# Input projection weights loaded as fp32 halves and cast on chip, with the engines' calls reordered

## What was changed

The four groups of `w_in` go over SyncE's queue in fp32, each in two halves of 512 KB, into two staging areas: the place that `w_o` takes later, and the arena behind `ya`. VectorE casts the first half of each group to bf16 and ScalarE the second. Groups come in the order 1, 0, 2, 3, and each area is used twice. `w_o` stays on GpSimd's queue and waits for casts of group 2 (its place was a staging area). The waits of tiles 4 to 7 of `x` are gone. All five lists of calls and the ring of banks have a new order throughout the first part of the program.

```diff
-X_BEHIND = {4: 0, 5: 0, 6: 2, 7: 2}
+WIN_ORDER = (1, 0, 2, 3)
+WIN_STAGE = {1: 0, 0: 1, 2: 0, 3: 1}
...
+    wf = [wo_area.bitcast(F32).rearrange("p (h a b) -> p h a b", h=2, a=4) for wo_area in (r48[:, 8 * 2048:12 * 2048],)]
+    wf.append(arena[:, YAB // 4:YAB // 4 + 4096].rearrange("p (h a b) -> p h a b", h=2, a=4))
...
-        if t in X_BEHIND:
-
-            sp.wait_ge(m_win[X_BEHIND[t]], 16)
...
+    def win_no(k):
+
+        return WIN_ORDER.index(k) + 1
+
+    def sp_win(k, h):
+
+        if win_no(k) > 2:
+            was = WIN_ORDER[[WIN_STAGE[g] for g in WIN_ORDER].index(WIN_STAGE[k])]
+            if h == 0:
+                sp.wait_ge(v_wc, win_no(was))
+            else:
+                sp.wait_ge(a_wc, win_no(was))
+        sp.dma_start(out=wf[WIN_STAGE[k]][:, h, :, :],
+                     in_=win_d[:, k, 4 * h:4 * h + 4, :]).then_inc(m_wf[2 * WIN_STAGE[k] + h], 16)
...
     def sp_a():
-        sp_cst()
         sp_gpre()
         sp_load(0)
         sp_load(1)
         sp_load(2)
         sp_load(3)
+        sp_win(1, 0)
+        sp_win(1, 1)
         sp_load(4)
+        sp_cst()
+        sp_win(0, 0)
+        sp_win(0, 1)
         sp_load(5)
         sp_load(6)
         sp_load(7)
         sp_load(8)
+        sp_win(2, 0)
+        sp_win(3, 0)
+        sp_win(2, 1)
+        sp_win(3, 1)
+        sp_gains()
...
-    def pool_win(k):
-        if k == 1:
-
-            pool.wait_ge(m_x[1], 16)
-        pool.dma_start(out=win_sb[:, k, :, :], in_=win_d[:, k, :, :]).then_inc(m_win[k], 16)
-
     def pool_wo(k2):
+        if k2 == 0:
+            pool.wait_ge(v_wc, win_no(2))
+        else:
+            pool.wait_ge(a_wc, win_no(2))
...
     def pe_a():
+        pe_c1()
         pe_norm(1, 0)
+        pe_c2()
         pe_norm(1, 1)
         pe_norm(1, 2)
         pe_norm(1, 3)
         pe_xa(0, 0)
-        pe_c1()
         pe_xa(0, 1)
-        pe_c2()
...
+    def act_wc(k):
+
+        act.wait_ge(m_wf[2 * WIN_STAGE[k] + 1], 16 * (1 if win_no(k) <= 2 else 2))
+        act.activation(out=win_sb[:, k, 4:8, :], in_=wf[WIN_STAGE[k]][:, 1, :, :], func=AF.Copy).then_inc(a_wc, 1)
...
+    def dve_wc(k):
+
+        dve.wait_ge(m_wf[2 * WIN_STAGE[k]], 16 * (1 if win_no(k) <= 2 else 2))
+        dve.tensor_copy(out=win_sb[:, k, 0:4, :], in_=wf[WIN_STAGE[k]][:, 0, :, :]).then_inc(v_wc, 1)
...
+        else:
+            dve.wait_ge(v_wc, 4)
+            dve.wait_ge(a_wc, 4)
         dve.tensor_tensor(out=yb[:, hd, 0:N], in0=bank("u", k, hd)[:, 0:N], in1=tb[hd % 2][:, 0:N], op=ALU.mult).then_inc(v_yb, 1)
```

More of the change, by code:

```diff
@@ L223, in _build @@
     m_ya = [S("m_ya%d" % n) for n in range(2)]
-    m_win = [S("m_win%d" % k) for k in range(4)]
+    m_wf = [S("m_wf%d" % k) for k in range(4)]
+    v_wc, a_wc = S("v_wc"), S("a_wc")
     m_wo = [S("m_wo%d" % k) for k in range(2)]
@@ L340, in sp_a @@
         sp_load(11)
-        sp_gains()
         sp_load(12)
         sp_load(13)
-        sp_load(14)
         sp_store(0)
         sp_store(1)
+        sp_load(14)
+        sp_load(15)
+        sp_load(16)
         sp_store(2)
         sp_store(3)
-        sp_load(15)
         sp_store(4)
@@ L352, in sp_a @@
         sp_store(6)
-        sp_load(16)
         sp_store(7)
         sp_store(8)
+        sp_gvb()
+        sp_h2(8)
         sp_store(9)
-        sp_store(10)
-        sp_h2(8)
-        sp_gvb()
         sp_h2(9)
         sp_h2(10)
+        sp_store(10)
         sp_store(11)
+        sp_store(12)
         sp_vns()
         sp_h2(11)
-        sp_store(12)
+        sp_h2(12)
         sp_store(13)
-        sp_h2(12)
+        sp_store(14)
         sp_h2(13)
+        sp_store(15)
         sp_h2(14)
+        sp_store(16)
         sp_h2(15)
         sp_h2(16)
-        sp_store(14)
-        sp_store(15)
-        sp_store(16)
     def sp_program():
@@ L547, in pool_a @@
         pool_tp(0, 2)
+        pool_wri()
+        pool_tp(0, 3)
+        pool_wo(1)
         pool_wo(0)
-        pool_tp(0, 3)
         pool_tp(1, 0)
@@ L571, in pool_a @@
         pool_acc(2, 1)
+        pool_wup_first(0)
+        pool_wup_first(1)
+        pool_vs()
         pool_acc(2, 2)
@@ L575, in pool_a @@
         pool_tp(4, 2)
-        pool_wup_first(0)
-        pool_wup_first(1)
-        pool_vs()
         pool_tp(4, 3)
+        pool_vs2()
         pool_acc(2, 3)
-        pool_vs2()
+        pool_acc(3, 0)
+        pool_unit(0, 0, 0)
+        pool_unit(0, 0, 1)
+        pool_unit(0, 0, 2)
         pool_wup_first(2)
         pool_wup(0, 3)
[L584 to L587, removed]
         pool_acc(3, 1)
@@ L605, in pool_a @@
         pool_unit(0, 4, 1)
+        pool_wup(0, 6)
         pool_wup(0, 7)
@@ L669, in pe_v @@
         if t == 0:
-            pe.wait_ge(m_win[0], 16)
+            pe.wait_ge(v_wc, win_no(0))
+            pe.wait_ge(a_wc, win_no(0))
         out = pe_ring("v", k, s)
@@ L781, in pe_a @@
         pe_norm(1, 4)
+        pe_norm(1, 5)
         pe_s(0, 0)
         pe_s(0, 1)
+        pe_s(0, 2)
         pe_u(0, 0)
         pe_u(0, 1)
-        pe_s(0, 2)
+        pe_u(0, 2)
         pe_s(0, 3)
@@ L812, in pe_a @@
         pe_wo(0, 0)
+        pe_g(1, 0)
         pe_ri(1, 0)
+        pe_ri(1, 1)
         pe_norm(1, 8)
-        pe_ri(1, 1)
         pe_u(1, 0)
         pe_u(1, 1)
-        pe_u(1, 2)
         pe_s(1, 2)
+        pe_s(1, 3)
         pe_wo(0, 1)
@@ L827, in pe_a @@
         pe_ri(1, 3)
+        pe_wo(0, 2)
+        pe_norm(1, 10)
+        pe_u(1, 2)
+        pe_norm(1, 11)
         pe_u(1, 3)
[L829 to L832, removed]
         pe_xa(2, 0)
+        pe_norm(2, 0)
         pe_xa(2, 1)
@@ L836, in pe_a @@
         pe_v(2, 1)
+        pe_ss(1, 1)
         pe_v(2, 2)
         pe_v(2, 3)
-        pe_ss(1, 0)
+        pe_norm(2, 1)
         pe_wo(0, 3)
-        pe_norm(2, 0)
         pe_xa(2, 2)
         pe_xa(2, 3)
+        pe_s(2, 0)
+        pe_s(2, 1)
+        pe_ss(1, 0)
         pe_ri(2, 0)
+        pe_u(2, 0)
+        pe_u(2, 1)
+        pe_ri(2, 1)
+        pe_u(2, 2)
+        pe_s(2, 2)
+        pe_norm(2, 2)
+        pe_s(2, 3)
+        pe_wo(1, 0)
+        pe_u(2, 3)
         pe_g(2, 0)
         pe_g(2, 1)
[L847 to L859, removed]
         pe_norm(1, 12)
@@ L862, in pe_a @@
         pe_g(2, 3)
+        pe_wo(1, 1)
         pe_norm(2, 3)
         pe_ri(2, 2)
+        pe_ss(2, 1)
+        pe_norm(1, 13)
         pe_ri(2, 3)
-        pe_ss(2, 1)
-        pe_v(3, 0)
-        pe_norm(1, 13)
         pe_wo(1, 2)
         pe_norm(1, 14)
+        pe_v(3, 0)
         pe_v(3, 1)
@@ L875, in pe_a @@
         pe_wo(1, 3)
+        pe_xa(3, 0)
+        pe_xa(3, 1)
+        pe_ss(2, 0)
         pe_norm(2, 4)
-        pe_xa(3, 0)
-        pe_ss(2, 0)
-        pe_xa(3, 1)
         pe_xa(3, 2)
         pe_xa(3, 3)
+        pe_s(3, 0)
+        pe_s(3, 1)
         pe_wo(2, 0)
+        pe_u(3, 0)
+        pe_ri(3, 0)
+        pe_ri(3, 1)
         pe_norm(2, 5)
+        pe_u(3, 1)
+        pe_norm(2, 6)
+        pe_wo(2, 1)
         pe_g(3, 0)
         pe_g(3, 1)
[L886 to L894, removed]
         pe_g(3, 2)
         pe_g(3, 3)
+        pe_norm(2, 7)
         pe_ri(3, 2)
+        pe_s(3, 2)
+        pe_s(3, 3)
         pe_ri(3, 3)
-        pe_norm(2, 7)
-        pe_s(3, 2)
+        pe_norm(1, 16)
         pe_u(3, 2)
-        pe_s(3, 3)
-        pe_norm(1, 16)
         pe_u(3, 3)
-        pe_xa(4, 0)
         pe_norm(2, 8)
         pe_v(4, 0)
+        pe_wo(2, 2)
+        pe_xa(4, 0)
         pe_xa(4, 1)
         pe_xa(4, 2)
+        pe_xa(4, 3)
         pe_ss(3, 1)
[L911 to L915, removed]
         pe_s(4, 0)
         pe_s(4, 1)
+        pe_wo(2, 3)
+        pe_u(4, 0)
+        pe_ss(3, 0)
         pe_s(4, 2)
+        pe_norm(2, 9)
+        pe_ri(4, 0)
+        pe_u(4, 1)
+        pe_ri(4, 1)
+        pe_u(4, 2)
         pe_s(4, 3)
-        pe_ri(4, 0)
-        pe_ri(4, 1)
-        pe_norm(2, 9)
         pe_g(4, 0)
@@ L925, in pe_a @@
         pe_g(4, 2)
+        pe_u(4, 3)
+        pe_wo(3, 0)
+        pe_ri(4, 2)
         pe_g(4, 3)
-        pe_u(4, 2)
-        pe_u(4, 3)
-        pe_ri(4, 2)
         pe_ri(4, 3)
-        pe_wo(3, 0)
         pe_norm(2, 10)
@@ L937, in pe_a @@
         pe_unit(0, 1, 0)
+        pe_norm(2, 11)
         pe_ss(4, 1)
-        pe_norm(2, 11)
         pe_unit(0, 1, 1)
+        pe_wo(3, 2)
         pe_unit(0, 1, 2)
-        pe_wo(3, 2)
+        pe_norm(2, 12)
+        pe_ss(4, 0)
         pe_unit(0, 2, 0)
-        pe_norm(2, 12)
         pe_unit(0, 2, 1)
-        pe_ss(4, 0)
         pe_wo(3, 3)
         pe_unit(0, 2, 2)
+        pe_unit(0, 3, 0)
         pe_norm(2, 13)
-        pe_unit(0, 3, 0)
+        pe_unit(0, 3, 1)
+        pe_unit(0, 3, 2)
         pe_wo(4, 0)
-        pe_unit(0, 3, 1)
         pe_norm(2, 14)
-        pe_unit(0, 3, 2)
         pe_unit(0, 4, 0)
         pe_unit(0, 4, 1)
+        pe_unit(0, 4, 2)
         pe_norm(2, 15)
-        pe_unit(0, 4, 2)
         pe_unit(0, 5, 0)
@@ L1203, in act_a @@
         act_r1(0, 3)
+        act_wc(1)
+        act_sq1(1, 0)
```

(352 more changed lines are left out.)

77 lines of the change are left out of this document (27 added, 50 removed), and 30 rows, old and new, of the table RING_SEQ.

## The computation

```python
def layer(x, ...):
    hn = rmsnorm(x, g_pre1)
    z = hn @ w_in
    gate_a = z[..., :D_A]
    xa = z[..., D_A:2 * D_A]
    u = z[..., 2 * D_A:2 * D_A + D_B]
    v = z[..., 2 * D_A + D_B:]
    xa_c, new_conv = causal_dwconv(xa, conv_prev, w_conv_a, b_conv_a)
    h, h_last = rg_lru(xa_c, h0, w_r, b_r, w_i, b_i, lam, reset_first)
    ya = rmsnorm(h * jax.nn.gelu(gate_a), g_out_a)
    vn = layernorm(v, g_v, b_v)
    yb = rmsnorm(spatial_gate(u, vn, w_s, b_s), g_out_b)
    mix = jnp.concatenate([ya, yb], axis=-1) @ w_o
    x = x + rmsnorm(mix, g_post1)
    hn2 = rmsnorm(x, g_pre2)
    up = hn2 @ w_up
    upc, new_ffn = causal_dwconv(up, ffn_prev, w_conv_f, b_conv_f)
    f = (jax.nn.gelu(upc[..., :D_FF]) * upc[..., D_FF:]) @ w_down
    x = x + rmsnorm(f, g_post2)
```

## The kernel as it stood

| | before |
|---|---|
| median of 3 runs | 841.48 us (840.8 to 886.95) |
| the profiled execution, its time | 842.36 us |
| its span, slowest core (of 833.8 to 841.3 on the 8 cores) | 841.3 us |
| TensorE busy in the span | 771.6 us (92%) |
| VectorE busy | 575.3 us (68%) |
| ScalarE busy | 517.1 us (61%) |
| GpSimd busy | 241.2 us (29%) |
| GpSimd's DMA queue: MB, share of 16 engines' span | 56.14 MB, 41.0% |
| SyncE's DMA queue: MB, share of 16 engines' span | 25.85 MB, 9.9% |

### Profiler output for the unedited kernel

One profiled execution on the slowest core, in us unless ns is written; L12 is line 12 of the kernel. 1 busy time (PEld: TensorE's weight loads), 2 busy tenths in 40 slices (PEclk: granted clock), 3 DMA queues, 4 the chain that ended last, 5 costly groups with the idle time before them and its releaser, 6 DMA issues.

```text
span 841.3 us, 15771 instructions; the slowest of 8 cores (833.8 to 841.3 us)
## 1 busy us (share of the span) xinstructions
PE 771.6 (92%) x4822; PEld 439.8 (52%) x4822; DVE 575.3 (68%) x1007; ACT 517.1 (61%) x995; POOL 241.2 (29%) x303
## 2 busy tenths in 40 slices
PE   1979899898977987999999999999999999999995
PEld 0334444444444544666666444467777677644442
DVE  3579999999997786888888211178888888821111
ACT  3189898898887898677777211176776766721111
POOL 3200203004031233455554200034444444410000
PEclk9979999999998999999999999999999999999998
DMA  7992253433564767878775663334344343204333
GB/s 184 173 216 66 76 138 90 119 82 102 111 128 103 149 107 121 188 126 138 134 132 101 139 124 51 50 51 71 56 77 68 60 77 65 38 16 67 51 51 50
DMA packets 31747, 83.00 MB, mean 99 GB/s; under 512 B 11952, under 2 KB 12720, under 8 KB 30768
## 3 DMA queue, kind: packets, MB, share of 16 engines
q0 software_dynamic: 15216, 56.14, 41.0%
q1 hardware_dynamic: 16448, 25.85, 9.9%
HBM read 99.67 MB, written 20.62 MB: 143 GB/s over the span
## 4 chain that ended last, share of the span: by engine, by line
PE 70%; DVE 9%; issue 8%; DMA 6%; ACT 5%; POOL 1%; DVEq 0%; ACTq 0%; SPq 0%; POOLq 0%
PE ps L1002 36%; PE ps L1036 21%; PE ps L662 5%; PE ps L742 3%; DMA sb_xio<-x 3%; PE ps L1006 3%; DMA sb_r<-w_in 2%; DMA h<-sb_hn2T 2%; DVE sb_arena L1731 1%; DVE sb_arena L1560 1%; DVE sb_arena L1633 1%; PE ps L673 1%; DVE sb_xio L1739 1%; DVE sb_sm L1583 1%; DVE sb_hn2T L1578 1%
## 5 line engine op out<-in xcount | busy, mean ns | idle before, releaser
L1002 PE MATMUL ps<-sb_hn2T,sb_xio 128*128 128x343 bf16 (+1 forms) x2304 | 350.8, 311 | 5.2 <-DVE sb_arena L2025 3.1
L2025 DVE SCALAR_TENSOR_TENSOR sb_arena<-ps,sb_cst,sb_arena 128x341 f32<-128x341 f32 (+2 forms) x576 | 303.5, 591 | 53.5 <-ACT sb_arena L1486 53.4
L1002 PEld LDWEIGHTS ps<-sb_hn2T,sb_xio 128*128 128x128 bf16 x2304 | 222.5, 98 | 117.5 <-issue 6.8
L1486 ACT ACTIVATE sb_arena<-ps,sb_cst 128x341 f32<-128x341 f32 (+2 forms) x288 | 186.4, 654 | 76.8 <-PE ps L1002 51.2
L512 POOL TENSOR_TENSOR sb_arena<-sb_arena 128x342 bf16<-128x342 f32 x144 | 131.2, 915 | 203.5 <-ACT sb_arena L1460 173.1
L1036 PE MATMUL ps<-sb_r,sb_arena 128*128 128x512 bf16 x816 | 176.4, 379 | 0.0
L1036 PEld LDWEIGHTS ps<-sb_r,sb_arena 128*128 128x128 bf16 x816 | 79.8, 98 | 95.9
L2051 DVE SCALAR_TENSOR_TENSOR sb_bc<-ps,sb_smf,sb_bc 128x1024 f32<-128x1024 f32 x17 | 21.8, 1284 | 155.4 <-ACT sb_smf L1513 155.4
L1508 ACT ACTIVATE sb_xio<-ps 128x1024 bf16<-128x1024 f32 x17 | 17.4, 1024 | 142.8 <-PE ps L1036 142.8
L662 PE MATMUL ps<-sb_arena,sb_r 128*128 128x512 bf16 (+1 forms) x480 | 99.3, 363 | 2.6 <-DVE sb_arena L1571 1.5
L1460 ACT ACTIVATE sb_arena<-sb_arena 128x342 f32<-128x342 f32 x144 | 70.9, 496 | 2.5 <-DVE sb_arena L2025 2.4
(11 more groups left out here) (120 smaller groups left out, 638.7 us busy)
## 6 DMA issues: line engine op xcount, KB each, us to landing
sb_xio<-w_up POOLq DMA_DIRECT2D x48, 512.0 KB, 5.8
sb_xio<-x SPq DMA_DIRECT2D x17, 512.0 KB, 7.6
sb_xio<-x POOLq DMA_DIRECT2D x17, 512.0 KB, 6.1
y<-sb_xio SPq DMA_DIRECT2D x17, 512.0 KB, 3.7
y<-sb_bc POOLq DMA_DIRECT2D x17, 512.0 KB, 5.4
sb_r<-w_down POOLq DMA_DIRECT2D x12, 512.0 KB, 7.5
sb_r<-w_in POOLq DMA_DIRECT2D x4, 1024.0 KB, 19.3
h<-sb_hn2T SPq DMA_DIRECT2D x9, 256.0 KB, 3.3
```

Source lines behind the costliest of these rows:

```text
L1002: m = pe.matmul(bk[:, 0:n + 2], lhsT=wup[j % 3][:, kt, hb * 128:(hb + 1) * 128], rhs=hn2T[:, kt, t0:t0 + n + 2], start=(kt == 0), stop=(kt ...
L1486: act.activation(out=acc[:, 0:nq], in_=B[BANK[u] + i][:, 0:nq], func=AF.Identity, scale=C("wcf", 1, cc * 3), bias=C("bcf", 1, cc)).then_in ...
L2025: dve.scalar_tensor_tensor(out=acc[:, 0:nq], in0=bk[:, tap:tap + nq], scalar=C("wcf", 1, cc * 3 + tap), in1=acc[:, 0:nq], op0=ALU.mult, op ...
```

## Forecast, written ahead of the run

The prediction took DMA to set the pace in the first 60 us. Gains of 2 + 5 + 3 us, less 2 to 3 us lost to a full VectorE, gave about 7 us: 834 us, range 825 to 844 us.

## Timing with the edit

New time over old: 1.0186, so slower.

The changed kernel is slower, though whether by more than 2% stays open. Its median is 857.17 us (four runs, 856.01 to 863.53); beside it the kernel before had 847.88 us as the median of four runs that include one at 886.95 and one at 854.29. The ratio to the kernel before is 1.0186, 95% interval 1.0145 to 1.0226. With all later runs of this study the kernel before has a median of 842.3 us, so the loss is about 15 us.

What follows compares the result with a forecast made beforehand.

Steps and rivals of the forecast that it cites:

- the DMA time that was to be saved: First 60 us: moving 4.19 MB to SyncE's queue saves about 12 us, x and weights in by 48 us instead of 60.
- the start: TensorE's first projection, at 24.60 us before the change, should start 2 us earlier.
- The idle time between 40 and 60 us: TensorE's 5.7 us of idle time there should mostly go, counted as 5 us gained.
- The low clock: TensorE's low granted clock, mean 0.74 from 40 to 60 us: perhaps 3 us of it should go.
- The casts: Four casts of 2048 elements per engine add at most 10 us on VectorE and 8 us on ScalarE, falling in gaps.
- Its fear: From 80 to 120 us VectorE is busy 39.16 us of 40, so 2 to 3 us of gain are lost.
- a gain of 7 us: Forecast net effect of the whole change, giving a time of 834 us.
- The strongest counter-case: Casts miss the gaps, full VectorE carries 8 to 10 us through later blocks, new order gives nothing back: 848 us.

## Review

### Why the prediction was wrong

**The main cause.** The loss comes from DMA calls that the new lists put in bad places: the constants behind 5.2 MB of other loads, the gate weights behind three convolution taps (their share is small and within the noise), and two loads of `w_up` right ahead of a store of h that ScalarE waits for. With these calls moved back, and the new load path, the casts, the staging areas and the rest of the new order kept, the kernel took 842.9 us, a ratio of 1.0023 (0.9996 to 1.0051) to the kernel before, instead of 857.2 us and 1.0186. This kernel is called the repaired one below. Of the 14.3 us, the constants alone gave back 4.5 (857.2 to 852.7), the gate weights on top of them 1.7 (to 851.0), and the `w_up` loads on top of both 8.1. Taken the other way round, the `w_up` loads alone gave 3.4 (857.2 to 853.8) and the two small loads on top of them 10.8. The parts do not add up in a fixed way. By the intervals of the ratios such a step is known to about 4 to 6 us each way: the 1.7 and the 3.4 are not clear of noise, the others are.

**Why nothing was gained: the DMA time that was to be saved.** The prediction took 12 us off the DMA engines, because 4.19 MB of `w_in` would move at 3.3 us per MB instead of 6.2. This step failed. The profile counts the bytes that a load writes; the same fp32 weights are 4.19 MB when the transfer casts them and 8.39 MB when it does not. They took 26 us of all 16 engines on either path, both kernels read 99.67 MB from memory, and over the first 90 us the queues were busy for 71.4% before and 74.4% after. All of `w_in` was in by 48.7 us before and by about 50 us after. The 12 us are, as measured, nothing; the tiles of x only changed places with the weights, and `w_o` came 17 us later. The repaired kernel, equal to the kernel before within its interval, bears this out.

**Why time was lost: the start.** The prediction let the first projection begin 2 us earlier, because the data comes faster. It began at 31.66 us instead of 24.60. ScalarE works off its list in order, and between the squares of tiles 2 and 3 and their norms stands the call that needs the constants. In the diff the constants move from the head of SyncE's list to its ninth place, behind 5.2 MB of other loads, while ScalarE's call stays where it is. They landed 18.2 us after issue, and ScalarE stood 8.15 us; TensorE, behind it, stood 6.3 us. With the constants alone put back at the head the first projection was at 26.78 us and the time 852.7 us. The gate weights, issued at 42.8 us instead of 16.4, kept TensorE waiting another 6.55 us. The prediction counted megabytes and did not ask who waits for the smallest of them.

**The idle time between 40 and 60 us.** The prediction read TensorE's 5.7 us of idle time there as waiting for late tiles and let them go. In the repaired kernel TensorE is busy 14.31 us of these 20, against 14.29 before, though tile 4 is squared at 26.5 us instead of 44.91. TensorE's waits in that stretch were, in the kernel before and then in the repaired one (in total, times, longest):

```profile
PE ps L717 <- ACT sb_arena L1083: 4.9, 3, 3.7
PE ps L706 <- ACT sb_arena L1113: 0.8, 1, 0.8
...
PE ps L740 <- ACT sb_arena L1106: 3.3, 4, 1.6
PE ps L672 <- DVE sb_arena L1608: 2.1, 1, 2.1
```

The first and the third line are the same wait, for ScalarE's normalised v, which frees the PSUM bank for the gate matmuls. A part of it did come from a late tile: ScalarE had waited 1.43 us for tile 4 and then squared it ahead of that work, and with the tile early the wait fell by 1.6 us. The rest is a chain of VectorE and ScalarE calls that an earlier load does not shorten, and a wait for VectorE's copy (2.1 us) took up what was won. That is read from the waits and the lists, and was not tried by itself. Full DMA engines stood beside this idle time; they did not cause most of it.

**The low clock.** 3 us were to come back. The granted clock from 40 to 60 us was 0.75 in the changed kernel (0.74 before) and fell to 0.90 from 60 to 80 us as well (0.97 before); TensorE had stood idle 7.5 us of the first 20. In the repaired kernel it was 0.83 and 1.00.

**The casts.** The prediction allowed up to 10 us on VectorE and 8 on ScalarE. VectorE's took 1.22 us each, 4.9 in all, about half; ScalarE's took 1.9 each, 7.6 in all. Its fear was that they would cost time on a full VectorE between 80 and 120 us. VectorE was busy 37.40 us of 40 there, and 39.24 in the repaired kernel, against 39.16 before: the casts were done by 63 us. But casts stand between landing and use. With the new path alone under the old order of calls, the first projection waited for a cast and came 1.7 us later, the first of group 2 came 3.7 us later, and the kernel was slower by 0.52% (0.35 to 0.68%). What was to be a gain of 7 us is, for the load path measured by itself, a loss of 4. That the new order, once repaired, hides this cost is seen in 842.9 us; which of its moves does so was not tried.

**The new order of calls.** The prediction gave it no term of its own and no reason for that. It has both signs: it needs the early tiles (on the old load path it took 873.7 us, with ScalarE waiting 40.3 us for x), and it brought the collision at 243 us. The store of h, 256 KB, took 14.6 us beside two loads of `w_up` and 4.4 to 5.6 us with them behind it. In that stretch there are 1120 packets under 512 B, and GpSimd's queue moved 2.10 MB in 576 packets, half of it the two loads of `w_up` and half two loads of x, one of which stood ahead of the store in the repaired kernel too. The Trainium skill, page "DMA: Bandwidth & Descriptors", section "Queues, rings and completion order", says that each DMA engine goes round the queues that have work, a packet at a time. By that rule a store of small packets gets a smaller share of the bytes than a load of large ones beside it; the 14.6 against 4.4 us are in line with it, but no run here tells this rule from another way of sharing. ScalarE's wait of 8.87 us for the store became 0.9 us once the loads came later.

**What held.** Tile 4 was squared 17 us earlier, VectorE's casts cost less than was allowed for, and they fell before 80 us. The strongest counter-case, 848 us through a VectorE that carries the casts along, was too small and had the wrong engine; the time came out at 857.2 us through waits for DMAs.

### What to carry to other kernels

When a change reorders lists that engines work off in order, take each call that moved later and look for its first user; the smallest load can hold the first matmul, whatever the bandwidth. Before two queues are compared by time per megabyte, find out which side of a casting load the megabytes count: bytes written in bf16 are half of the bytes read in fp32. Full DMA engines beside an idle engine are no proof that the one waits for the other: follow the releaser of the wait. A store whose buffer is soon needed again should not be issued together with bulk loads.
